# The expert stage of a hybrid decoder layer: two of twelve weight residuals from VectorE to GpSimd, and the SwiGLU gate written out in another order

**Trace summary.** How to read it: one execution, slowest core, us unless ns; L and a number is a source line. 1 busy time by engine, 2 the same in 40 slices (tenths; PEclk the granted TensorE clock), 3 DMA queues, 4 the chain that set the end, 5 groups by cost and what they waited for, 6 DMA issues and landing times. The chain is left out here.

```text
span 2979.9 us, 36531 instructions
## 1 busy us (share of the span) xinstructions
PE 2629.2 (88%) x13181; PEld 1958.1 (66%) x13181; DVE 1814.4 (61%) x2324; ACT 1345.7 (45%) x1418; POOL 476.8 (16%) x342
## 2 busy tenths in 40 slices
PE   8699999888987999979975299999999999999970
PEld 5376555588985555548833177777777777777760
DVE  0434444333775555531014488888888888888877
ACT  0233222132324344420001277777777777777750
POOL 0000222000002122200001422222222222222214
PEclk9799999898998999879986599999999999999985
DMA  2100544132213211232123399999999999999964
GB/s 84 60 1 2 195 169 166 40 97 62 86 47 101 89 33 60 57 94 73 36 102 103 97 406 368 367 367 367 369 365 369 366 368 366 369 368 367 367 228 173
DMA packets 240095, 581.16 MB, mean 195 GB/s; under 512 B 25344, under 2 KB 114496, under 8 KB 234816
## 3 DMA queue, kind: packets, MB, share of 16 engines
q1 hardware_dynamic: 221384, 503.17, 47.2%
q0 software_dynamic: 17312, 76.57, 6.9%
q10 hardware_dynamic: 1296, 0.01, 0.0%
HBM read 546.87 MB, written 32.71 MB: 194 GB/s over the span
## 5 line engine op out<-in xcount | busy, mean ns | idle before, releaser
L2083 DVE TENSOR_TENSOR w_lo<-w_raw,w_hi 128x2048 fp32r<-128x2048 f32 x290 | 660.9, 2293 | 87.1 <-ACT w_hi L2040 87.1
L2040 ACT ACTIVATE w_hi<-w_raw 128x2048 fp32r<-128x2048 f32 x290 | 554.2, 1916 | 122.2 <-PE banks L1984 122.0
L1984 PE MATMUL banks<-w_hi,x_hi 128*128 128x512 f32 x1024 | 323.2, 397 | 5.2 <-DVE x_lo L2087 5.2
L1984 PE MATMUL banks<-w_hi,x_lo 128*128 128x512 f32 x1024 | 316.5, 390 | 0.0
L1984 PE MATMUL banks<-w_lo,x_hi 128*128 128x512 f32 x1024 | 316.3, 390 | 0.0
L2083 DVE TENSOR_TENSOR w_lo<-mergedT,w_hi 128x2048 fp32r<-128x2048 f32 x98 | 224.1, 2287 | 52.0 <-ACT w_hi L2040 52.0
L2040 ACT ACTIVATE w_hi<-mergedT 128x2048 fp32r<-128x2048 f32 x98 | 187.6, 1915 | 108.2 <-SPq L1930 63.5
L1984 PEld LDWEIGHTS banks<-w_hi,x_hi 128*128 128x128 f32 x1024 | 187.8, 188 | 52.7 <-issue 17.2
L1984 PEld LDWEIGHTS banks<-w_lo,x_hi 128*128 128x128 f32 x1024 | 192.5, 188 | 41.2
L1984 PEld LDWEIGHTS banks<-w_hi,x_lo 128*128 128x128 f32 x1024 | 192.5, 188 | 40.7
L1956 POOL DMA_INDIRECT y_rows<-xT,to_row x33 | 50.5, 1530 | 906.9 <-ACT xT L2070 906.6
(11 more groups left out here) (399 smaller groups left out, 4619.0 us busy)
## 6 DMA issues: line engine op xcount, KB each, us to landing
w_raw<-in_exp_w_gu SPq DMA_DIRECT2D x194, 1024.0 KB, 7.0
w_raw<-in_exp_w_down SPq DMA_DIRECT2D x96, 1024.0 KB, 6.1
mergedT<-in_exp_w_gu SPq DMA_DIRECT2D x66, 1024.0 KB, 8.4
mergedT<-in_exp_w_down SPq DMA_DIRECT2D x32, 1024.0 KB, 4.9
w_x<-in_w_in SPq DMA_DIRECT2D x12, 1024.0 KB
out<-h SPq DMA_DIRECT2D x20, 512.0 KB
wz<-in_w_in SPq DMA_DIRECT2D x4, 2048.0 KB
h<-in_state_ssm SPq DMA_DIRECT2D x16, 512.0 KB
```

The costliest lines, as they stand in the source:

```text
L1984: mm = pe.matmul(banks[:, bank + c, :], x[:, k, :], part[:, s % NHI, j, c * 512:(c + 1) * 512], start=start, stop=last)
L2040: act.activation(w_hi[:, s % NHI], raw(s, par), ACT.Copy).then_inc(hi_ready, 1)
L2083: dve.tensor_tensor(w_lo[:, s % NHI], raw(s, par), w_hi[:, s % NHI].bitcast(F32), ALU.subtract).then_inc(lo_ready, 1)
```

**Old kernel.**

| what | value |
|---|---|
| median of 3 runs | 2981.74 us |
| lowest, highest | 2976.32, 2984.93 us |
| the profiled execution | 2981.74 us, its span 2979.9 us |
| mean granted TensorE clock | 0.927 |
| busy share of the span: PE, DVE, ACT, POOL | 88%, 61%, 45%, 16% |
| expert stage | about 1687 to 2890 us of the span |
| combine stage | the last 70 to 80 us |

**Task.**

```python
gu = xb @ w_gu[e] + b_gu[e]
g = jnp.minimum(gu[:, ::2], SWIGLU_LIMIT)
u = jnp.clip(gu[:, 1::2], -SWIGLU_LIMIT, SWIGLU_LIMIT)
h = (u + 1.0) * (g * jax.nn.sigmoid(SWIGLU_ALPHA * g))
return h @ w_dn[e] + b_dn[e]
```

**Modification.** In the experts, the low parts of slots 4 and 9 are made by GpSimd in place of VectorE, with a semaphore of their own (`lo_p` beside `lo_v`); SP and TensorE wait for the one or the other by slot. GpSimd makes that of slot 4 at the start of its `run`, ahead of `gather`, and that of slot 9 between `choose` and `scatter`. The gate becomes four VectorE operations a half in place of three: two clamps that read PSUM, then, once both are done, (u+1) times g, then times the sigmoid; ScalarE takes the sigmoid from the clamped g in SBUF. ScalarE makes the high part of slot 7 ahead of the first sigmoid and that of slot 11 ahead of the second. VectorE's order changes with this. The bias of the down product is added behind slot 11 and no longer behind the transposes in slot 9. In the route stage the `+ 1` on the biases goes.

```diff
-                pool.wait_ge(b_in, 64)
+                pool.wait_ge(b_high, 1)
                 pool.wait_ge(zeroed, 2)
-                pool.tensor_scalar(up[:, :, 1], up[:, :, 1], 1.0, None, ALU.add).then_inc(b_up, 1)
-                pool.wait_ge(b_high, 1)
                 pool.tensor_tensor(sb.b_all[E:2 * E], b_raw[E:2 * E], sb.b_all[E:2 * E].bitcast(F32), ALU.subtract).then_inc(b_low, 1)
...
-                act.wait_ge(b_up, 1)
+                act.wait_ge(b_in, 64)
                 act.activation(sb.b_all, b_raw, ACT.Copy).then_inc(b_high, 1)
...
+    POOL_SLOTS = (4, 9)
+    VEC_SLOTS = tuple(s for s in range(NW) if s not in POOL_SLOTS)
...
-            eng.wait_ge(lo_ready, it * NW + (NW + s + 1))
+            for slots, made in ((POOL_SLOTS, lo_p), (VEC_SLOTS, lo_v)):
+                if s in slots:
+                    eng.wait_ge(made, it * len(slots) + (len(slots) + slots.index(s) + 1))
...
+                def low(it, s, par):
+                    pool.wait_ge(hi_ready, it * NW + s + 1)
+                    pool.tensor_tensor(w_lo[:, s % NHI], raw(s, par), w_hi[:, s % NHI].bitcast(F32), ALU.subtract).then_inc(lo_p, 1)
...
                 def run(it, par):
                     e_next = expert(pool, it + 1)
+                    low(it, 4, par)
                     gather(it + 1, 1 - par)
                     choose(e_next, 1 - par)
+                    low(it, 9, par)
                     scatter(it, par)
...
-                                add_bias(par, 4, 4, False)
-                            mm = products(8 + q, j, h_hi, h_lo, 2 * q + j, 4, q == 0 and j == 0, q == 3 and j == 1)
+                            mm = products(8 + q, j, h_hi, h_lo, 2 * q + j, 4, q == 0 and j == 0)
                         mm.then_inc(w_used, 1)
-                    pe.sem_inc(y_ready, 1)
+                    add_bias(par, 4, 4).then_inc(y_ready, 1)
...
                 def sigmoid(it, h):
-                    act.wait_ge(gu_ready, it * 2 + h + 1)
-                    act.wait_ge(gu_read, it * 2 + h + 2)
-                    act.activation(halves(sg), pair(h)[:, :, :, 0], ACT.Sigmoid, scale=SW_ALPHA).then_inc(sig_out, 1)
+                    act.wait_ge(clamped, it * 2 + h + 1)
+                    act.activation(sg, g_c, ACT.Sigmoid, scale=SW_ALPHA).then_inc(sig_out, 1)

                 def run(it, par):
-                    for s in range(AHEAD, 7):
+                    for s in range(AHEAD, 8):
                         high(it, s, par)
                     sigmoid(it, 0)
-                    high(it, 7, par)
                     high(it, 8, par)
                     turned_high(it + 1, U_H0, h_hi, 0)
                     high(it, 9, par)
                     high(it, 10, par)
+                    high(it, 11, par)
                     sigmoid(it, 1)
-                    high(it, 11, par)
...
+                def clamp(it, h):
+                    pair = banks[:, 2 * h:2 * h + 2, :].rearrange("p c (f t) -> p c f t", t=2)
+                    two = lambda t: t.rearrange("p (c f) -> p c f", c=2)
+                    dve.wait_ge(gu_ready, it * 2 + h + 1)
+                    dve.tensor_scalar(two(g_c), pair[:, :, :, 0], SW_LIMIT, None, ALU.min).then_inc(clamped, 1)
+                    dve.tensor_scalar(two(u_c), pair[:, :, :, 1], SW_LIMIT, -SW_LIMIT, ALU.min, ALU.max).then_inc(gu_read, 1)
+
                 def gate(it, h):
+                    dve.wait_ge(clamped, it * 2 + h + 1)
+                    dve.wait_ge(gu_read, it * 2 + h + 3)
+                    dve.scalar_tensor_tensor(out=u_c, in0=u_c, scalar=1.0, in1=g_c, op0=ALU.add, op1=ALU.mult).then_inc(multiplied, 1)
+                    dve.wait_ge(multiplied, it * 2 + h + 1)
                     dve.wait_ge(sig_out, it * 2 + h + 1)
-                    dve.tensor_scalar(halves(u_c), pair(h)[:, :, :, 1], SW_LIMIT + 1.0, 1.0 - SW_LIMIT, ALU.min, ALU.max).then_inc(clipped, 1)
-                    dve.tensor_tensor(halves(g_c), pair(h)[:, :, :, 0], halves(sg), ALU.mult).then_inc(gu_read, 1)
-                    dve.wait_ge(clipped, it * 2 + h + 1)
-                    dve.wait_ge(gu_read, it * 2 + h + 3)
-                    dve.scalar_tensor_tensor(out=hid[:, h * 512:(h + 1) * 512], in0=g_c, scalar=SWISH_TOP, in1=u_c,
-                                             op0=ALU.min, op1=ALU.mult).then_inc(hid_ready, 1)
+                    dve.tensor_tensor(hid[:, h * 512:(h + 1) * 512], u_c, sg, ALU.mult).then_inc(hid_ready, 1)

                 def run(it, par):
-                    for s in range(AHEAD, 7):
-                        low(it, s, par)
+                    low(it, 5, par)
+                    low(it, 6, par)
+                    clamp(it, 0)
                     gate(it, 0)
                     low(it, 7, par)
                     low(it, 8, par)
                     turned_low(it + 1, U_H0, h_hi, h_lo, 0)
-                    low(it, 9, par)
                     low(it, 10, par)
+                    clamp(it, 1)
                     gate(it, 1)
                     low(it, 11, par)
```

More of the change, by code:

```diff
@@ L1 @@
-import math
 from contextlib import ExitStack, contextmanager
@@ L1670, in stage_route @@
         first_in = sem("first_in")
-        b_in, b_up, b_high, b_low = sem("b_in"), sem("b_up"), sem("b_high"), sem("b_low")
+        b_in, b_high, b_low = sem("b_in"), sem("b_high"), sem("b_low")
         b_raw = sb.xT[0:2 * E].rearrange("p k t -> p (k t)")[:, 0:3 * D]
-        up = b_raw[:, 0:2 * FF].rearrange("p (f t) -> p f t", t=2)
         bc = lambda t: t.broadcast_to((P, NT, E))
@@ L1852, in stage_experts @@
     HALF = 2 * FF // 2
-    SWISH_TOP = SW_LIMIT / (1.0 + math.exp(-SW_ALPHA * SW_LIMIT))
+    POOL_SLOTS = (4, 9)
+    VEC_SLOTS = tuple(s for s in range(NW) if s not in POOL_SLOTS)
     with ExitStack() as ctx:
@@ L1867, in stage_experts @@
         x_in, from_put, to_put, carried, picked = (sem(n) for n in ("x_in", "from_put", "to_put", "carried", "picked"))
-        w_used, hi_ready, lo_ready = (sem(n) for n in ("w_used", "hi_ready", "lo_ready"))
+        w_used, hi_ready, lo_v, lo_p = (sem(n) for n in ("w_used", "hi_ready", "lo_v", "lo_p"))
         turned, turned_hi, turned_lo = (sem(n) for n in ("turned", "turned_hi", "turned_lo"))
-        gu_ready, gu_read, clipped, sig_out, hid_ready = (sem(n) for n in ("gu_ready", "gu_read", "clipped", "sig_out", "hid_ready"))
+        gu_ready, gu_read, clamped, sig_out, hid_ready, multiplied = (sem(n) for n in (
+            "gu_ready", "gu_read", "clamped", "sig_out", "hid_ready", "multiplied"))
         y_ready, y_copied, y_stored = (sem(n) for n in ("y_ready", "y_copied", "y_stored"))
@@ L1899, in items @@
             return n
[L1901 to L1905, removed]
         def expert(eng, it):
@@ L1979, in turn, with products, add_bias @@
                     mm.then_inc(turned, 1)
[L1981 to L1985, removed]
+                def products(s, j, hi, lo, k, bank, start):
+                    for x, parts in ((hi, (w_hi[:, s % NHI], w_lo[:, s % NHI])), (lo, (w_hi[:, s % NHI],))):
+                        for part in parts:
+                            for c in range(2):
+                                mm = pe.matmul(banks[:, bank + c, :], x[:, k, :], part[:, j, c * 512:(c + 1) * 512], start=start, stop=False)
+                            start = False
                     return mm
-                def add_bias(par, bank, row, stop):
+                def add_bias(par, bank, row):
                     for c in range(2):
-                        mm = pe.matmul(banks[:, bank + c, :], pick[:, par, :], sb.b_all[:, (row + c) * 512:(row + c + 1) * 512], start=False, stop=stop)
+                        mm = pe.matmul(banks[:, bank + c, :], pick[:, par, :], sb.b_all[:, (row + c) * 512:(row + c + 1) * 512], start=False, stop=True)
                     return mm
@@ L2006, in run @@
                             pe.wait_ge(picked, it + 1)
-                        add_bias(par, 2 * h, 2 * h, True).then_inc(gu_ready, 1)
+                        add_bias(par, 2 * h, 2 * h).then_inc(gu_ready, 1)
                     pe.wait_ge(y_copied, it + 1)
@@ L2082, in low @@
                     dve.wait_ge(hi_ready, it * NW + s + 1)
-                    dve.tensor_tensor(w_lo[:, s % NHI], raw(s, par), w_hi[:, s % NHI].bitcast(F32), ALU.subtract).then_inc(lo_ready, 1)
+                    dve.tensor_tensor(w_lo[:, s % NHI], raw(s, par), w_hi[:, s % NHI].bitcast(F32), ALU.subtract).then_inc(lo_v, 1)
                 def turned_low(it, unit, hi, lo, k0):
@@ L2116, in _ @@
                 dve.sem_inc(gu_read, 2)
-                dve.sem_inc(lo_ready, NW)
+                dve.sem_inc(lo_v, len(VEC_SLOTS))
+                dve.sem_inc(lo_p, len(POOL_SLOTS))
                 for s in range(AHEAD):
```

**Outcome.** New time over old: 1.0404, so slower.

The changed kernel takes 3100.88 us (median of 4 runs, 3095.84 to 3102.07) against 2979.21 us before (4 runs): ratio 1.0404, 95% interval 1.0385 to 1.0422. It is 122 us slower, inside the stated range and 22 us under the forecast. Its profiled execution has a span of 3102.3 us.

A forecast was written before the change was run, and what follows sets the result against it. The prediction took TensorE to bound the kernel. It summed 2981.7 + 104 (waits behind the lock) + 38 (clock falls) - 1 (route stage) = 3123 us, range 3065 to 3195, with chance 0.50 for waits partly lowering the clock.

The forecast's parts named there:

- The bound: Expert stage: TensorE is the bound at 37.09 us an item; loads are held back by the pipeline, not the reverse.
- The lock: Expert stage: GpSimd's SBUF subtraction, 4.45 us, excludes VectorE's two-SBUF-operand operations, so slot 10 and the second gate come late.
- The size of the wait: TensorE's waits for the gates, per item: 3.0 us odd, 3.5 even, mean 3.25; 104 us over 32 items.
- The clock: After TensorE's wait the clock may fall, costing 1.6 us; three in four taken, 1.2 us an item, 38 in all.
- (a): Rival: the lock holds in the expert stage but TensorE's clock stays at full speed, 3085 us; chance 0.25.
- (b): Rival: the lock, and the clock stays low for the rest of the item, 3229 us; chance 0.11.
- Gate, order, bias, ScalarE: Expert stage: moved bias taken as 0 (pause may change by 0.2 us), ScalarE's earlier high parts nothing.
- Slot 4: GpSimd holds the lock to 2044.48; slot 4 is used only behind the first bias, so TensorE does not wait.
- Transfers: Raw buffers of slots 4 and 9 come free 2.6 and about 3.5 us later, holding up loads; cost nothing.
- The route stage: Without the 2.91 us `+ 1`, the bias subtraction ends before `lg`; `gt` takes 0.3, gaining 1.3 us on VectorE's chain.

**Why the prediction was right, and where its steps missed.**

**The bound** was read rightly: TensorE is full, loads are held back by the pipeline. In the changed kernel SP's queue still waits for low parts only, VectorE's and GpSimd's.

**The lock** was read rightly from the earlier trace rows, place and price: GpSimd's 4.45 us against 4.5 measured from release to end, slot 10 held, the second gate late, TensorE waiting at the second turn.

**The size of the wait** was put at 3.25 us an item, 104 in all. The second turn is 2.5 us late, and with the small pieces beside it (0.35) an item without a fall of the clock is 2.85 us longer, 91 in all. Two steps of the sum were too large. I put a wait of 0.5 to 0.6 us at the first turn of even items, for the table load of the sigmoid; there is none at any first turn of the stage. ScalarE loads the table ahead of its wait for the clamp, in its own idle time:

```profile
2123.64 1.28 ACT L2048 ACT_TABLE_LOAD   x1
2125.69 0.63 ACT L2048 ACTIVATE xT<-xT 128x512 f32<-128x512 f32 x1 [0.77 <-DVE xT L2092]
```

And I added durations of 2.29 us where VectorE starts one subtraction each 2.20 us, and charged the handing over of the lock at each change. By my numbers the second gate ends 20.1 us behind the first bias; in the odd item it ends 2182.52 - 2163.21 = 19.3 us behind it. The even item is 0.5 us later, as forecast, but by the other table load, ahead of GpSimd's slot 4.

**The clock** was put at 1.2 us an item, and 38 in all. By the granted clock in 10 us stretches from 1720 to 2980 the shortfall is 39.1 us of full speed, 1.27 an item; by the filled wait it is worth 30. Rivals (a), a clock that stays up, and (b), one low for the rest of the item, are both out: it comes back after 3.4 us. That three falls in four would be taken was a guess, and 23 of 32 came close to it by luck; the price of one, put at 1.6 us, is 1.4. The two waits that I had gone by, 1.48 us without a fall and 1.95 with one, stand among sparser work, but the runs are in line with them: 1.6 us never lowered the clock, 1.9 us did in 5 places of 15, and 2.1 and 2.6 us in most.

**Gate, order, bias, ScalarE**: put at nothing, measured at nothing, but only while VectorE is free. With the slots moved these parts are worth 50 of the 122 us together. The longer gate was in my timeline of the item, yet not named as a cost.

**Slot 4** was put at nothing for itself. The first turn does not wait, as I said, but the hold is worth 35 us through the second gate. In the sum this was contained, since each time was carried forward; in my expectation for the run with slot 4 alone I looked at the next deadline only and missed it.

**Transfers**: nothing, as forecast; the longest wait of SP's queue in the stage grew from 4.7 to 6.2 us and TensorE waited for no load. **The route stage**: `lg` to `eq` took 2.76 us and takes 1.45 now, 1.3 less as forecast:

```profile
1621.72 0.57 DVE L1779 TENSOR_TENSOR lg<-banks,br 128x32 f32<-128x32 f32 x5 [17.77 <-PE banks L1732]
...
1622.93 0.32 DVE L1785 TENSOR_TENSOR gt<-lg,top 128x160 f32<-128x160 f32 x1
1623.17 0.32 DVE L1786 TENSOR_TENSOR eq<-lg,top 128x160 f32<-128x160 f32 x1
```

The sum of what was measured: 32 x 2.85 = 91 us of waiting and 23 x 1.36 = 31 of the clock, 122 as measured. Both terms of the forecast were too large, 104 and 38, and that is the 22 us between it and the result.

**What to carry to other kernels.**

Work moved from VectorE to GpSimd does not leave VectorE if both read SBUF and VectorE has two operands there: the moved work takes VectorE's time at twice the price (4.5 us for 2.2). Look for pairs of such operations in the profile before, and put behind the hold only what nobody waits for; with the same two slots moved, the order on VectorE decided some 100 of 122 us. Carry a hold forward to every later deadline, not just the next, as the slack of an engine that is 90% busy is used up only far behind it.

**What the runs showed of the hardware.**

- Waits of TensorE of 1.6 us between dense products left the clock at 1.00 throughout the stage, those of 1.9 us with the old gate brought it to 0.50 in 5 places of 15, and those of 2.1 and 2.6 us in the changed kernel in 23 of 32. In the changed kernel it was back after about 3.4 us, at a cost of about 1.4 us. Filling the wait with 1.8 us of matmuls kept it up.
- A pair of bias matmuls on 64 rows between matmuls on 128 rows had a pause of 0.35 us in the weight loads ahead of it and one of 0.36 us behind it; on 128 rows, half of them zeros, it had neither. That was worth 0.41 us a pair, 1.23 us an item.
- GpSimd's fill of 8 KB a partition takes 3.51 us as bf16 and holds nobody; its subtraction of the same buffer takes 4.5 us and holds VectorE's subtractions for all of it, but not VectorE's clamps, which read PSUM. The profile shows such a wait inside the instruction: 5.61 us for a subtraction of 2.2.
